# Key norms of an RWKV-7 layer spread to their heads by one fp32r product instead of an fp32 one

### What does this kernel compute?

```python
xx = shift_right(x, 1) - x
k = (x + xx * mu[2]) @ w_rkv[1]
...
kk = (k * k_k).reshape(B, S, H, N).astype(f32)
kk = kk / jnp.maximum(jnp.linalg.norm(kk, axis=-1, keepdims=True), 1e-12)
...
xs = (seq_major(r_h), seq_major(heads(decay)), seq_major(k_h), seq_major(v_h),
      seq_major(-kk), seq_major(kk * a_h))
_, y = lax.scan(rwkv7_step, jnp.zeros((B, H, N, N), f32), xs)
```

### Which lines change?

The inverse norms are no longer fp32 rows multiplied in fp32. Each tile's are split into a part rounded to fp32r (rows 0 to 15) and the remainder (rows 32 to 47) of the same tile, and the table of ones has ones for both row groups, so one fp32r product adds the two. For this, `head_of` has each head's column twice, so that the sums arrive in both row groups. `rn` is now one tile instead of two, the split tile is double-buffered, VectorE has two more instructions a tile, and the set-up has two more selects and a copy on GpSimd and two more memsets on VectorE.

```diff
@@ -311,7 +311,10 @@
         hid = [weights.hidden[:, at:at + 2 * T].rearrange("q (x t) -> q x t", x=2) for at in (0, 2 * T)]
 
         head_of, spread_of = (weights.heads[:, at:at + KC * P].rearrange("q (c p) -> q c p", c=KC) for at in (0, KC * P))
-        rn = [weights.spare[:, at:at + T] for at in (2 * T, 3 * T)]
+        spread_rounded = weights.heads_rounded[:, KC * P:2 * KC * P].rearrange("q (c p) -> q c p", c=KC)
+        LOW_ROWS = 32
+        rn = weights.spare[:, 2 * T:3 * T]
+        rn_split = [weights.spare_rounded[:, 3 * T:4 * T], sb("rn_split", [P, T], f32r)[:, :]]
         kT = [weights.keys_t[:, at:at + KC * T].rearrange("q (c t) -> q c t", c=KC) for at in (0, KC * T)]
         halves = iter(weights.arena[:, at:at + T] for at in range(0, 10 * T, T))
         sq, ta, bh, kn, kk = ([next(halves), next(halves)] for i in range(5))
@@ -354,7 +357,7 @@
         yt_ready = csem("yt_ready"); carried = csem("carried"); xx_ready = csem("xx_ready"); raw_ready = csem("raw_ready")
         mix_hi = csem("mix_hi"); mix_lo = csem("mix_lo"); k_made = csem("k_made"); kT_ready = csem("kT_ready")
         sq_ready = csem("sq_ready"); ss_made = csem("ss_made"); ss_taken = csem("ss_taken"); norm_root = csem("norm_root")
-        rn_ready = csem("rn_ready"); spread = csem("spread"); hid_hi = csem("hid_hi"); hid_lo = csem("hid_lo"); sa_ready = csem("sa_ready")
+        rn_ready = csem("rn_ready"); rn_inverse = csem("rn_inverse"); rn_high = csem("rn_high"); spread = csem("spread"); hid_hi = csem("hid_hi"); hid_lo = csem("hid_lo"); sa_ready = csem("sa_ready")
         hid_made = csem("hid_made"); hid_ready = csem("hid_ready"); z_made = csem("z_made"); zw_taken = csem("zw_taken")
         za_taken = csem("za_taken"); lw_ready = csem("lw_ready"); knf_ready = csem("knf_ready"); cum_ready = csem("cum_ready")
         cm_ready = csem("cm_ready"); ends_ready = csem("ends_ready"); exp_ready = csem("exp_ready")
@@ -382,7 +385,7 @@
         fill_constants(nc, k, a, weights.arena[:, 0:P], weights.arena[:, P:P + 1], pS[:, 0:P], credited, first_loads)
 
 
-        SET_UP = 7
+        SET_UP = 10
         LAG = 3
         exps = lambda n: 2 * n
 
@@ -549,10 +552,13 @@
                     last = G.memset(lw[i][:, :, 0:1], 0.0)
                 last.then_inc(set_up, 1)
                 pool.wait_ge(set_up, 5)
-                for h in range(2):
-                    at = spread_of[:, :, h * HD:(h + 1) * HD]
-                    G.affine_select(out=at, in_=at, pattern=[[-2, KC], [0, HD]], compare_op=ALU.not_equal, fill=1.0,
-                                    base=-h, channel_multiplier=1).then_inc(set_up, 1)
+                for n, row in enumerate((0, LOW_ROWS)):
+                    for h in range(2):
+                        at = spread_of[:, :, h * HD:(h + 1) * HD]
+                        G.affine_select(out=at, in_=at, pattern=[[-2, KC], [0, HD]], compare_op=ALU.not_equal, fill=1.0,
+                                        base=-h - row, channel_multiplier=1).then_inc(set_up, 1)
+                    pool.wait_ge(set_up, 7 + 2 * n)
+                G.tensor_copy(spread_rounded[:, :, :], spread_of[:, :, :]).then_inc(set_up, 1)
 
                 pool.wait_ge(lora_loaded, 32)
                 for at, n, mu in ((0, LW, MU_W), (LW, LA, MU_A)):
@@ -741,7 +747,7 @@
                     if tt + 2 < NT:
                         square_x(tt + 2)
                     act.wait_ge(ss_taken, CREDIT + tt + 1)
-                    nc.scalar.activation(rn[tt % 2][:, :], rn[tt % 2][:, :], ACT.Sqrt).then_inc(norm_root, 1)
+                    nc.scalar.activation(rn, rn, ACT.Sqrt).then_inc(norm_root, 1)
                     if tt + 2 < NT:
                         root_x(tt + 2)
 
@@ -873,8 +879,8 @@
                 def take_sums(tt):
                     dve.wait_ge(ss_made, CREDIT + KC * (tt + 1))
 
-                    dve.wait_ge(spread, CREDIT + KC * (tt - 1))
-                    V.tensor_scalar(rn[tt % 2][:, :], pS[:, 0:T], 1e-24, None, ALU.max).then_inc(ss_taken, 1)
+                    dve.wait_ge(rn_ready, CREDIT + tt)
+                    V.tensor_scalar(rn, pS[:, 0:T], 1e-24, None, ALU.max).then_inc(ss_taken, 1)
 
                 def low_hidden(tt):
                     dve.wait_ge(hid_hi, CREDIT + tt + 1)
@@ -883,7 +889,14 @@
 
                 def invert_norms(tt):
                     dve.wait_ge(norm_root, CREDIT + tt + 1)
-                    V.reciprocal(rn[tt % 2][:, :], rn[tt % 2][:, :]).then_inc(rn_ready, 1)
+                    V.reciprocal(rn, rn).then_inc(rn_inverse, 1)
+                    dve.wait_ge(rn_inverse, CREDIT + tt + 1)
+                    dve.wait_ge(spread, CREDIT + KC * (tt - 1))
+                    split = rn_split[tt % 2]
+                    V.tensor_copy(split, rn).then_inc(rn_high, 1)
+                    dve.wait_ge(rn_high, CREDIT + tt + 1)
+                    low = slice(LOW_ROWS, 2 * LOW_ROWS)
+                    V.tensor_tensor(split[low, :], rn[low, :], split[low, :].bitcast(f32), ALU.subtract).then_inc(rn_ready, 1)
 
                 def decays(tt, p):
                     n = KC * tt + p
@@ -928,8 +941,9 @@
                 V.memset(head_of[:, :, :], 0.0).then_inc(heads_set, 1)
                 dve.wait_ge(heads_set, 1)
                 for h in range(2):
-                    at = head_of[h * HD:(h + 1) * HD, :, :].rearrange("q p c -> q (p c)")[:, h:KC * P:P + 2]
-                    V.memset(at, 1.0).then_inc(heads_set, 1)
+                    for row in (0, LOW_ROWS):
+                        at = head_of[h * HD:(h + 1) * HD, :, :].rearrange("q p c -> q (p c)")[:, row + h:KC * P:P + 2]
+                        V.memset(at, 1.0).then_inc(heads_set, 1)
                 def low_panel(p):
                     dve.wait_ge(wk_hi, p + 1)
                     V.tensor_tensor(wk[:, LO, p, :, :].rearrange("p c f -> p (c f)"), panels[p % 4],
@@ -1076,7 +1090,7 @@
                     n = KC * tt + p
                     pe.wait_ge(sq_ready, CREDIT + n + 1)
                     if p == 0:
-                        pe.wait_ge(heads_set, 3)
+                        pe.wait_ge(heads_set, 5)
                         pe.wait_ge(ss_taken, CREDIT + tt)
                     T_.matmul(pS[:, 0:T], head_of[:, p, :], sq[p % 2][:, :], start=(p == 0), stop=(p == KC - 1))\
                       .then_inc(ss_made, 1)
@@ -1086,7 +1100,7 @@
                     pe.wait_ge(set_up, SET_UP)
                     pe.wait_ge(rn_ready, CREDIT + tt + 1)
                     pe.wait_ge(kk_ready, CREDIT + n)
-                    T_.matmul(pB[:, 0:T], spread_of[:, p, :], rn[tt % 2][:, :], start=True, stop=True).then_inc(spread, 1)
+                    T_.matmul(pB[:, 0:T], spread_rounded[:, p, :], rn_split[tt % 2], start=True, stop=True).then_inc(spread, 1)
 
                 def hidden(tt, half):
                     if tt == 0:
```

### Where does the old version spend its time?

One profiled execution on the slowest core, in us unless ns is written; L12 is line 12 of the kernel. 1 busy time (PEld: TensorE's weight loads), 2 busy tenths in 40 slices (PEclk: granted clock), 3 DMA queues, 4 the chain that ended last, 5 costly groups with the idle time before them and its releaser, 6 DMA issues. The chain is left out here.

```text
span 1484.5 us, 37209 instructions; the slowest of 8 cores (1469.5 to 1484.5 us)
## 1 busy us (share of the span) xinstructions
PE 1356.7 (91%) x15301; PEld 1213.4 (82%) x15301; DVE 979.1 (66%) x1510; ACT 796.4 (54%) x1439; POOL 553.5 (37%) x484
## 2 busy tenths in 40 slices
PE   1799899989989999976999999999999999999996
PEld 1788888878877788875889999999997777999996
DVE  5338876786798725145657677776776645777776
ACT  3357676666665421332667776667665424544444
POOL 2013322331464421634343544544534320244432
PEclk9999999999999999996999999999999999999999
DMA  5525542443467753265152222122311108365550
GB/s 143 98 56 111 132 107 69 115 121 94 131 153 195 196 153 125 78 186 191 52 187 88 66 82 83 64 89 71 119 59 38 45 30 223 93 181 173 170 171 29
DMA packets 152053, 169.55 MB, mean 114 GB/s; under 512 B 8830, under 2 KB 134990, under 8 KB 151886
## 3 DMA queue, kind: packets, MB, share of 16 engines
q1 hardware_dynamic: 151886, 167.18, 39.6%
HBM read 115.11 MB, written 52.04 MB: 113 GB/s over the span
## 5 line engine op out<-in xcount | busy, mean ns | idle before, releaser
L1750 DVE CAST_PREDICATED t<-masks_memory,bank_inv 128x512 f16<-128x512 uint32 x128 | 91.2, 712 | 95.6 <-PE bank_inv L1949 90.0
L1691 ACT ACTIVATE u<-bank_inv 128x512 f16<-128x512 f32 (+1 forms) x192 | 111.3, 598 | 78.5 <-PE bank_inv L1930 76.3
L574 POOL TENSOR_TENSOR arena<-arena 128x256 f32<-128x256 f32 x64 | 50.6, 791 | 239.1 <-ACT arena L715 214.2
L2150 POOL TENSOR_TENSOR w_split<-w_raw,w_split 128x1024 fp32r<-128x1024 f32 x22 | 77.6, 3529 | 161.9 <-ACT w_split L2266 161.9
L1070 PE MATMUL pK<-mix_even,weights 128*128 128x256 f32 x768 | 117.0, 304 | 14.9 <-issue 14.9
L1070 PE MATMUL pK<-mix_odd,weights 128*128 128x256 f32 x768 | 120.1, 309 | 0.9 <-POOL mix_odd L583 0.9
L1070 PEld LDWEIGHTS pK<-mix_even,weights 128*128 128x128 f32 x768 | 104.6, 197 | 18.6 <-issue 15.2
L1070 PEld LDWEIGHTS pK<-mix_odd,weights 128*128 128x128 f32 x768 | 106.6, 200 | 5.2 <-POOL mix_odd L583 1.1
L1591 POOL TENSOR_TENSOR x_sum<-x 128x512 f32<-128x512 bf16 x32 | 37.0, 1156 | 197.3 <-ACT x L1691 197.3
L1579 POOL TENSOR_TENSOR tT<-att_b,masks_memory 128x1024 f16<-128x1024 f32 x32 | 76.1, 2377 | 53.7 <-DVE att_b L1808 53.7
L1750 DVE CAST_PREDICATED tT<-masks_memory,bank_inv 128x512 f16<-128x512 uint32 x128 | 90.0, 703 | 4.4 <-PE bank_inv L1949 2.9
(11 more groups left out here) (314 smaller groups left out, 3897.4 us busy)
## 6 DMA issues: line engine op xcount, KB each, us to landing
scratch_rows<-arena SPq DMA_DIRECT2D x64, 386.0 KB, 4.0
w_raw<-in_ffn_w_in_dram SPq DMA_DIRECT2D x44, 512.0 KB, 5.2
first_rows<-scratch_rows SPq DMA_DIRECT2D x16, 772.0 KB, 4.8
rows<-scratch_rows SPq DMA_DIRECT2D x16, 772.0 KB, 5.4
w_raw<-in_ffn_w_out_dram SPq DMA_DIRECT2D x22, 512.0 KB, 6.2
xb<-in_x_dram SPq DMA_DIRECT2D x8, 1024.0 KB, 11.2
y_normed<-y_both SPq DMA_DIRECT2D x8, 1024.0 KB, 11.3
y_both<-y_normed SPq DMA_DIRECT2D x7, 1028.0 KB, 9.4
```

Of the source, the lines that this page charges most:

```text
L574: G.tensor_tensor(out_rows[i][:, :, SA:SA + C], kk[i][:, :].rearrange("q (c t) -> q c t", t=C), ex[i][:, PRE, :, 0:C], ALU.mult).then_inc( ...
L1691: nc.scalar.activation(out, in_, ACT.Copy, scale=scale).then_inc(took["act"][chain_of[name]][g], 1)
L1750: V.copy_predicated(halves_of_heads(table, m, part), halves(mask.bitcast(u32), m, part).unsqueeze(1).to_broadcast([P, GH, HC // m, m]), b. ...
L2150: nc.gpsimd.tensor_tensor(split(f % 2, LO, OUT), raw[slot(f)][:, OUT, :], split(f % 2, HI, OUT).bitcast(f32), ALU.subtract).then_inc(w_lo_ ...
```

### How long did it take before?

| | us |
|---|---|
| median of 3 runs | 1484.49 (1480.28 to 1519.09) |
| profiled execution, its own time and span | 1484.5 |
| slowest and fastest core in it | 1484.5, 1469.5 |
| TensorE busy over the span | 1356.7 (91%) |
| VectorE busy over the span | 979.1 (66%) |
| ScalarE busy over the span | 796.4 (54%) |
| GpSimd busy over the span | 553.5 (37%) |
| the 128 matmul records of the spread, first to last start | 101.2 to 507.7 |

### Faster or slower?

Faster: a run takes 0.58% less time than it did.

The changed kernel took 1476.35 us (median of 12 runs, 1471.51 to 1483.58), the kernel before 1486.48 us in the runs beside it (12 runs). The ratio is 0.9942, with a 95% interval of 0.9923 to 0.9961: 8.6 us gained, give or take 2.8 us. By the 2% rule that is "same"; it is a clear gain all the same, since the interval lies wholly under 1. Ratios and their intervals leave out the runs in which the cores of one die show a lower granted clock and the time is some per cent longer (here two of the kernel before, 1519.09 and 1540.96 us), so they are not the ratios of the medians, which lie 10.1 us apart.

The account below looks back on a forecast made before the run. The prediction took TensorE to set the pace in the keys stage. From 1484.5 us it took off 9 for the product and added 1 for VectorE's work: 1476.5 us, predicted as 1477, range 1468 to 1486 us.

Parts of the forecast that it names:

- TensorE's saving a step: Keys stage, spread product: as one fp32r product it holds TensorE about 0.14 us instead of 0.34, 0.20 us less a step.
- The raw sum: Keys stage: TensorE's 0.20 us less a step comes to 13 us over 64 steps, before any share is taken.
- The share that reaches the end: Keys stage: 70% of TensorE's 13 us was counted as reaching the end, 9 us gained.
- The product's term: Keys stage, spread product in fp32r: 9 us gained at the end, 70% of 13 us.
- What holds the rest back: Keys stage: TensorE's 17.8 us wait for VectorE's kk is reached earlier; VectorE's 25.5 us wait for the product should shrink.
- VectorE's two added instructions: Once a tile on VectorE: under 1 us a tile, 7 us in all, of which 1 us was charged.
- The longer set-up on GpSimd: Set-up: two more selects and one copy, some 2.5 us, lie inside GpSimd's 11.74 us load wait and cost nothing.
- The way to the other side: Keys stage: VectorE's in-order chain sets the steps, the product's saving vanishes and 7 us are added, giving 1491 us.

### Why was the prediction right, and which of its terms were not?

The prediction was 1477 us, a gain of 8 us; 1476.35 us were measured, a gain of 8.6 us by the ratio of 0.9942. The main cause is the one it named: the keys stage is set by TensorE's time, and the spread of the inverse norms as one fp32r product instead of an fp32 one takes 0.32 us off TensorE in a step. That is shown from both sides. With the fp32r product alone, nothing added on VectorE, the kernel was 12.6 us faster than before (0.9915). With 0.24 us of extra TensorE work a step put into the changed kernel, 15.4 us in all, the gain was gone (1.0027, 12.6 us above the changed kernel).

- **TensorE's saving a step, forecast 0.20 us: too small.** It is 0.32 us (1.97 us to 1.65 us from the start of the spread to the next product of the sums). The forecast took the gap from the spread to the next key product as all that the fp32 product holds, and 0.14 us, a twelfth of the row of key products behind it, as what an fp32r product holds. Part of the fp32 product's hold shows only in the record behind it: the first key product's record is 0.47 us long behind the fp32 spread and 0.28 us behind the fp32r one, which also made that twelfth too large (the others follow at 0.12 us). The raw sum was therefore 20.5 us over 64 steps, not 13 us. The Trainium skill's page "FP8 and Floating Point Precision", section "TensorE Precision Notes", says that true FP32 is four passes through the array. With one column streamed a cycle, as the page "TensorE: Matmul & The Clock Gate", section "Step-by-step: what each phase is for", of the Trainium skill has it, and the fp32r product counted as one pass, three passes of 256 columns fewer would by estimate be 0.32 us at 2.4 GHz. The trace agrees with its 0.32 us.
- **The share that reaches the end, forecast 70%: too large for the change.** 12.6 of 20.5 us (62%) arrived with the product alone and 8.6 us (42%) with the whole change; of work added to TensorE about 80% did. The product's term was put at 9 us and measured 12.6 us, give or take 4; that the total fitted is due in part to two errors that cancel, a saving too small and a share too large. These shares carry the intervals of the runs: 40 to 82% for the 62%, 28 to 56% for the 42%.
- **What holds the rest back: the waits right in kind, the clock left out.** TensorE's wait for `kk`, the keys that VectorE scales, was to grow and VectorE's wait for the spread to shrink. As medians of the cores the first went from 16.8 to 22.1 us, the second from 21.8 to 7.9 us. So some 5 us of TensorE's saved time are now spent waiting for VectorE (4 us if all of TensorE's waits are counted, 28.8 to 33.0 us). The forecast had no term for TensorE's clock. In the profiled executions its mean over the cores from 100 to 400 us is 0.988 before and 0.971 after, and over the whole span, in the runs that the ratios rest on, it is 0.9715 and 0.9662. By estimate from these rows that is 5 us of full-speed TensorE time in the 300 us, or 8 us over the span. It came with the faster product and not with VectorE's additions: 0.9662 with the fp32r product and no additions, 0.9728 with the additions beside the fp32 product, and 0.9696 with two products a step added to the changed kernel. On core 0 TensorE stood 2.18 us for `kk` shortly before its clock fell to 0.50, where it had stood 1.34 us before the change and the clock stayed at 1.00. Waits and clock together are about the size of the 12 us that did not arrive; no run holds the clock still, so how they share them, and that the longer wait brings the fall, is read from traces and not shown by experiment.
- **VectorE's two added instructions, forecast under 1 us a tile, 7 us in all, of which 1 us shows.** The size was right: 0.89 us a tile, 7.1 us. Alone beside the fp32 product they cost 1.5 us (between -2 and +5), which agrees. Beside the fp32r product the two runs with and without them differ by 4.0 us (between -1 and 9): they may cost more than 1 us there, up to the whole of 7.1 us, and that stays open.
- **The longer set-up on GpSimd, forecast nothing.** Right: four selects of 2.69 us in all and the copy of 1.04 us end at 15.1 us, after which GpSimd still waited 10.08 us for a load (11.74 us before the change). The rows of the kernel after:

```profile
11.30 2.69 POOL L558 TENSOR_SCALAR_AFFINE_SELECT heads<-heads 128x512 f32<-128x512 f32 x4
14.05 1.04 POOL L561 CAST heads_rounded<-heads 128x1024 fp32r<-128x1024 f32 x1
25.16 2.26 POOL L565 TENSOR_TENSOR lora_prev<-lora_cur,vec 128x512 f32<-128x512 f32 x2 [10.08 <-DMA lora_cur<-in_rwkv_a_dram]
```

- **The way to the other side, VectorE's chain sets the steps, 1491 us.** It did not come: the added VectorE work alone moved the kernel by 1.5 us, not 7. Nor was the gain due to the norms reaching VectorE sooner: with three quarters of the old delay put back (VectorE released 0.24 us later in 53 of 64 steps) the changed kernel still ran at 0.9934 of before.

### What carries over to other kernels?

An fp32 product of a small table among fp32r products costs more than the gap to the next record says: measure it from its start to a mark some products later, in both kernels or behind each kind of product in one. Splitting an operand into high and low parts and stacking the parts in unused rows of the same tile lets one fp32r product add them. It paid here, where TensorE sets the pace and one split serves 8 products. With the rounded part alone the kernel gained 12.6 us instead of 8.6 us; what the second part buys in accuracy is not measured here. Expect only a part of such a saving to reach the end, here 42 to 62%, and the rest to go into waits for the next busiest engine and into a lower granted clock, and look at how near that engine is before adding work to it. Compare the granted clock of the whole stage on every core, not of one window on one core: here the faster kernel ran at 0.971 where the slower one had 0.988, while core 7 showed 0.97 for both in the window from 250 to 300 us.

### What did the runs show of the hardware that was not expected?

What an fp32 product holds TensorE shows in part in the record of the first product behind it, and only there. Twelve unchanged fp32r products of 128x256 took 1.78 us behind an fp32 product and 1.60 us behind an fp32r one, on the same core and at a granted clock of 1.00. The first record is 0.47 us long behind the fp32 product and 0.28 us behind the fp32r one; the eleven others start 0.12 us apart in both kernels. The kernel after shows the same in its own step, behind the two fp32 products of the sums (whole row, then ended behind the first product):

```profile
256.33 0.60 PE L1095 MATMUL pS<-arena,heads 128*128 128x256 f32 x2
256.57 1.79 PE L1084 MATMUL pK<-mix_even,weights 128*128 128x256 f32 x12
...
256.57 0.47 PE L1084 MATMUL pK<-mix_even,weights 128*128 128x256 f32 x1
```

Less work on TensorE went with a lower granted clock. Over the whole span it was 0.9715 in the kernel before, 0.9662 in the changed kernel and in the one without VectorE's additions, and 0.9696 when two products a step were added to the changed kernel. No run shows what brings this about; on core 0 the clock fell shortly after TensorE had stood idle for 2.18 us.

The subtraction on 32 partitions (32x256) took 0.41 us, as the two-operand instruction of 128x256 in the same trace does (0.41 us at 188.02 us): a quarter of the partitions saved VectorE nothing. The cast with its one operand took 0.29 us on 128 partitions.
